# Weight pieces spread in exact proportion, lower halves placed a piece later, and the recurrence in three steps

### What does this kernel compute?

```python
def linear_of_norm(x, g, w):                 # every projection: rmsnorm, then a matmul
    return rmsnorm(x, g) @ w

# block 1: 32 heads in three mixers, then a gated feed-forward with a causal convolution
x = x + concat([dilated_mixer(pA), moba_mixer(qB, kB, vB), nsa_mixer(qC, kvC, gates)]) @ w_out
x = x + conv_ffn(rmsnorm(x), w_up, conv_w, conv_b, w_down)      # D_FF = 5632

# block 2: latent attention (16 heads, softmax over 192-wide scores) beside a gated recurrence
y_attn = mla_branch(c_q, c_kv, k_r) 
def rglru_branch(x_r, y_r):                  # 16 blocks of 128 channels
    xc = causal_conv4(x_r)
    r, i = sigmoid(xc @ w_rg_a + b_a), sigmoid(xc @ w_rg_x + b_x)
    log_a = -8 * r * softplus(-lru_lambda)
    a = exp(log_a)
    b = sqrt(1 - a * a) * (i * xc)           # the first position takes i * xc
    h = scan(h = a * h + b)
    return (h * gelu(y_r)) @ w_rnn_o
h = h + (g_attn * y_attn + g_rnn * y_rnn) @ w_out
h = h + peer_ffn(rms_norm(h))                # a gated mixture of 16384 experts, dense here
h = h + sigmoid(rms_norm(h) @ w_ple_gate) * (p @ w_ple_proj)
return rms_norm(h)
```

### Which lines change?

1. `weave` keeps the fillers left after each round at an exact share of the total, where it took a rounded-up share of what was left.
2. `place_loads` hands a buffer back before it places the next work, so that the upper half of the piece that will use it stands right after the piece that frees it. The lower half is a step of its own: at once in the first block's attention; from the feed-forward on one is held back to a later piece's take; in the second block's attention until the next step that is not a matmul group. The second form starts again after that stage.
3. The GELU of `y_r` and the recurrence are cut into steps that stand one and two pieces later. The square roots are made for two channel blocks in a row, and the product under the root is written with two operations instead of three, one of which was a reciprocal. The recurrence pairs are (0), (1, 2), ... (13, 14), (15).
4. In attention the reciprocal of the softmax sum is a step of its own (`shares`) right behind the step `front`; in the second block's attention a held lower half can stand between the two.
5. A branch of GpSimd for lower halves that no piece used is gone.

```diff
@@ linT
                 if kind in ("up", "xr"):
                     later(1, lambda: step("taps", L))
+                elif kind == "yr":
+                    later(1, lambda: step("yr2", L))
+                    later(2, lambda: step("yr3", L))
@@ weave
-        rounds = len(jobs) + lag + 1
+        rounds, total = len(jobs) + lag + 1, sum(f[1] for f in todo)
...
                 front(jobs[n])
+            if n < len(jobs):
+                step("shares", jobs[n])
             left = sum(f[1] for f in todo) + (now[0][1] if now[0] else 0)
-            advance(n, -(-left // (rounds - n)), False)
+            advance(n, left - total * (rounds - 1 - n) // rounds, False)
@@ recurrent
+        pair.append((j, sr.ap))
+        if j % 2 == 0 or j == 15:
+            later(1, lambda two=tuple(pair): step("rec2", two, a2, square_free))
+            later(2, lambda two=tuple(pair): step("rec3", two))
+            pair.clear()
@@ place_loads   (step("pace", 1) before the feed-forward, 0 before block 2, 1 after its attention)
+        held, most = [], None
+
+        def lows(left, need=-1):
+            while held and (len(held) > left or held[0] <= need):
+                p = pieces[held[0]]
+                raw_free[p["raw"]], raw_busy[p["raw"]] = ("lo", held[0]), False
+                made.append(("lo", held.pop(0)))
...
-                        made.append(("split", n["split"]))
-                        raw_free[p["raw"]], raw_busy[p["raw"]] = ("lo", n["split"]), False
+                        made.append(("hi", n["split"]))
+                        held.append(n["split"])
+                        if most is None:
+                            lows(0)
...
             if s[0] == "take":
                 if n["split"] <= n["take"]:
                     pump()
+                while n["split"] <= n["take"]:
+                    lows(len(held) - 1)
+                    pump()
                 n["take"] += 1
+                lows(most or 0, s[1])
             elif s[0] == "give":
-                pump()
                 p = pieces[s[1]]
                 if p["cut"]:
                     spl_free[p["spl"]], spl_busy[p["spl"]] = ("used", s[1]), False
                 else:
                     raw_free[p["raw"]], raw_busy[p["raw"]] = ("used", s[1]), False
+                pump()
+            elif s[0] == "pace":
+                most = s[1]
             else:
                 made.append(s)
+                if most == 0 and held and s[0] != "lin":
+                    lows(0)
+                    pump()
@@ vector_program, the recurrence
-                q.wait_ge(*done(("rec_t", j)))
-                e.tensor_scalar(z, w, 1.0, None, ALU.add).then_inc(*V.up())
-                q.wait_ge(*V.now())
-                e.reciprocal(z, z).then_inc(*V.up())
-                q.wait_ge(*V.now())
-                e.scalar_tensor_tensor(out=w, in0=w, scalar=0.5, in1=z, op0=ALU.mult, op1=ALU.mult
-                                       ).then_inc(*V.up(("rec_w", j)))
-                q.wait_ge(*done(("rec_s", j)))
...
+            elif k == "rec2":
+                _, two, a2, before = s
+                for x in before:
+                    q.wait_ge(*done(x))
+                for j, (_, r, w, _) in two:
+                    q.wait_ge(*done(("rec_a", j)))
+                    q.wait_ge(*V.now())
+                    e.scalar_tensor_tensor(out=a2, in0=r, scalar=0.25, in1=r, op0=ALU.mult, op1=ALU.mult).then_inc(*V.up())
+                    q.wait_ge(*V.now())
+                    e.scalar_tensor_tensor(out=w, in0=a2, scalar=0.25, in1=w, op0=ALU.add, op1=ALU.mult
+                                           ).then_inc(*V.up(("rec_w", j)))
+            elif k == "rec3":
+                for j, (xc, r, w, z) in s[1]:
+                    q.wait_ge(*done(("rec_s", j)))
+                    e.memset(w[:, 0:1], 0.5).then_inc(*V.up())
+                    q.wait_ge(*V.now())
+                    e.tensor_tensor(w, w, xc, ALU.mult).then_inc(*V.up())
...
```

More of the change, by code:

```diff
@@ L589, in program @@
     fence()
+    step("pace", 1)
     st.close()
@@ L654, in program @@
     n4 = scale(N4)["keys"]
+    step("pace", 0)
     step("fence", "block2")
@@ L728, in program @@
     step("lambda")
-    yt = [None] * 16
+    yt, pair = [None] * 16, []
+    square = SQ.next()
+    square_free = list(square.free)
+    a2, square.free = square.ap, [("rec_w", 15)]
     def recurrent(j):
@@ L802, in program @@
     weave(jobs, mla_front, mla_back, todo, 2)
+    flush()
     fence()
+    step("pace", 1)
     st2.close()
@@ L1450, in evac @@
                 e.activation(Y[:, n, :], L["u"], ACT.Square).then_inc(*A.up(("yr", n)))
-                q.wait_ge(*done(("yr2", n)))
-                e.activation(Y[:, n, :], Y[:, n, :], ACT.Tanh, scale=0.7978845608028654).then_inc(*A.up(("yr3", n)))
             elif kind == "sig":
@@ L1465, in scalar_program @@
             k = s[0]
-            if k == "split":
+            if k == "hi":
                 p = pieces[s[1]]
@@ L1572, in scalar_program @@
                              ).then_inc(*A.up(("rec_a", j)))
-                q.wait_ge(*done(("rec_w", j)))
-                e.activation(w, w, ACT.Sqrt).then_inc(*A.up(("rec_s", j)))
+            elif k == "rec2":
+                for j, (_, _, w, _) in s[1]:
+                    q.wait_ge(*done(("rec_w", j)))
+                    e.activation(w, w, ACT.Sqrt).then_inc(*A.up(("rec_s", j)))
+            elif k == "yr2":
+                y, n = Y[:, s[1]["n"], :], s[1]["n"]
+                q.wait_ge(*done(("yr2", n)))
+                e.activation(y, y, ACT.Tanh, scale=0.7978845608028654).then_inc(*A.up(("yr3", n)))
             elif k == "mla_o" and s[4] == "A":
@@ L1743, in vector_program @@
             k = s[0]
-            if k == "split":
+            if k == "lo":
                 p = pieces[s[1]]
@@ L1906, in vector_program @@
                     e.tensor_scalar(c[:, 3:4], c[:, 0:1], -scale, None, ALU.mult).then_inc(*V.up(("mx", id_)))
-                    q.wait_ge(*done(("e", id_, 0)))
-                    e.reciprocal(c[:, 7:8], c[:, 4:5]).then_inc(*V.up())
                 else:
@@ L1911, in vector_program @@
                                     ).then_inc(*V.up(("mx", id_)))
-                    q.wait_ge(*done(("e", id_, len(parts) - 1)))
+            elif k == "shares":
+                job = s[1]
+                parts, c, id_, nk = job["parts"], job["c"].ap, job["id"], (job["i"] + 1) * 128
+                q.wait_ge(*done(("e", id_, len(parts) - 1)))
+                if len(parts) == 1:
+                    e.reciprocal(c[:, 7:8], c[:, 4:5]).then_inc(*V.up())
+                else:
                     e.tensor_reduce(c[:, 7:8], c[:, 4:4 + len(parts)], AX, ALU.add).then_inc(*V.up())
@@ L1987, in vector_program @@
[L1987 to L1995, removed]
+            elif k == "yr2":
+                L = s[1]
+                y, n = Y[:, L["n"], :], L["n"]
+                q.wait_ge(*done(("yr", n)))
+                e.tensor_scalar(y, y, 0.044715, 1.0, ALU.mult, ALU.add).then_inc(*V.up())
+                q.wait_ge(*V.now())
+                e.tensor_tensor(y, y, L["u"], ALU.mult).then_inc(*V.up(("yr2", n)))
+            elif k == "yr3":
+                L = s[1]
+                y, n = Y[:, L["n"], :], L["n"]
+                q.wait_ge(*done(("yr3", n)))
+                e.scalar_tensor_tensor(out=y, in0=y, scalar=1.0, in1=L["u"], op0=ALU.add, op1=ALU.mult
+                                       ).then_inc(*V.up(("ev", L["id"], 0)))
+            elif k == "rec2":
+                _, two, a2, before = s
[14 more added lines that the diff above has]
+                    e.tensor_tensor(w, w, xc, ALU.mult).then_inc(*V.up())
+                    q.wait_ge(*V.now())
+                    e.tensor_tensor_scan(z, r, w, 0.0, ALU.mult, ALU.add).then_inc(*V.up())
+                    q.wait_ge(*V.now())
+                    e.scalar_tensor_tensor(out=Y[:, j, :], in0=Y[:, j, :], scalar=0.5, in1=z, op0=ALU.mult, op1=ALU.mult
+                                           ).then_inc(*V.up(("y", j)))
@@ L2089, in gpsimd_program @@
             k = s[0]
[L2090 to L2096, removed]
+            if k == "sq" and s[2]:
                 _, N, n, c, key, b, before = s
```

### Where does the old version spend its time?

The page is one execution under the profiler, slowest core; times in us unless marked ns, Lnnn a source line. Parts: engine busy times, 40 slices in busy tenths (PEclk is TensorE's granted clock), DMA queues, the critical chain, the costliest instruction groups (busy, mean ns, idle before and its releaser), DMA issues.

```text
span 4113.2 us, 67140 instructions
## 1 busy us (share of the span) xinstructions
PE 3928.4 (96%) x28266; PEld 3664.7 (89%) x28266; DVE 2532.6 (62%) x4344; ACT 1877.4 (46%) x2731; POOL 610.1 (15%) x474
## 2 busy tenths in 40 slices
PE   7999999999999988988999999999999999999998
PEld 7886889999999988887999999999999888888878
DVE  4454466666666677777555567777545455555565
ACT  3333345444444545555444444555444344444454
POOL 1000001000000120000000028888700000000011
PEclk9898999999999999999999999999999999999999
DMA  4432346666665554343656668888876677777744
GB/s 161 157 122 73 104 125 200 203 206 202 203 203 167 157 162 136 127 131 117 190 184 186 186 185 190 206 203 205 217 224 207 195 236 237 230 239 230 237 149 139
DMA packets 266414, 743.47 MB, mean 181 GB/s; under 512 B 60478, under 2 KB 87518, under 8 KB 265983
## 3 DMA queue, kind: packets, MB, share of 16 engines
q1 hardware_dynamic: 215422, 688.69, 54.0%
q0 software_dynamic: 50688, 50.49, 6.0%
HBM read 703.23 MB, written 35.83 MB: 180 GB/s over the span
## 4 chain that ended last, share of the span: by engine, by line
PE 76%; DVE 14%; ACT 6%; issue 2%; POOL 1%; DMA 0%; SPq 0%; DVEq 0%; ACTq 0%; POOLq 0%
PE ps L1192 51%; PE ps L1376 17%; DVE spl L1749 6%; ACT sph L1471 4%; PE ps L1201 2%; DVE t L1760 2%; PE ps L1301 1%; PE ps L1329 1%; DVE t L1671 1%; DVE t L1982 1%; PE ps L1311 1%; PE ps L1253 1%; POOL total L2102 1%; DVE t L1942 0%; ACT t L1550 0%
## 5 line engine op out<-in xcount | busy, mean ns | idle before, releaser
L1192 PE MATMUL ps<-hcat,sph 128*128 128x256 f32 x11840 | 2175.8, 286 | 64.7 <-DVE spl L1749 37.1
L1749 DVE TENSOR_TENSOR spl<-raw,sph 128x1024 fp32r<-128x1024 f32 (+2 forms) x1292 | 1543.8, 1197 | 1000.3 <-ACT sph L1471 999.0
L1192 PEld LDWEIGHTS ps<-hcat,sph 128*128 128x128 f32 x11840 | 1863.6, 194 | 90.4 <-DVE spl L1749 45.3
L1192 PE MATMUL ps<-hcat,spl 128*128 128x256 f32 x5920 | 1684.3, 285 | 0.0
L1471 ACT ACTIVATE sph<-raw 128x1024 fp32r<-128x1024 f32 (+2 forms) x1292 | 1315.2, 1025 | 797.5 <-PE ps L1192 530.2
L1192 PEld LDWEIGHTS ps<-hcat,spl 128*128 128x128 f32 x5920 | 1146.1, 194 | 0.0
L1192 PE MATMUL ps<-t,sph 128*128 128x256 f32 x3488 | 633.7, 284 | 32.2 <-DVE spl L1749 15.1
L1376 PE MATMUL ps<-sph,t 128*128 128x512 f32 x2048 | 646.2, 397 | 9.1 <-DVE t L2067 9.1
L1192 PEld LDWEIGHTS ps<-t,sph 128*128 128x128 f32 x3488 | 542.1, 191 | 40.0 <-DVE spl L1749 19.9
L1192 PE MATMUL ps<-t,spl 128*128 128x256 f32 x1744 | 493.2, 283 | 0.0
L1376 PEld LDWEIGHTS ps<-sph,t 128*128 128x128 f32 x2048 | 386.1, 189 | 102.8 <-DVE t L2067 9.3
(11 more groups left out here) (245 smaller groups left out, 2361.0 us busy)
## 6 DMA issues: line engine op xcount, KB each, us to landing
raw<-in_u_dense SPq DMA_DIRECT2D x256, 512.0 KB, 4.5
raw<-in_peer_v SPq DMA_DIRECT2D x256, 512.0 KB, 4.6
raw<-in_w_up SPq DMA_DIRECT2D x176, 512.0 KB, 4.3
raw<-in_w_down SPq DMA_DIRECT2D x80, 512.0 KB, 4.3
raw<-in_w_in SPq DMA_DIRECT2D x52, 512.0 KB, 4.1
gates_scratch<-t POOLq DMA_DIRECT2D x32, 512.0 KB, 2.9
raw<-in_w_xr SPq DMA_DIRECT2D x32, 512.0 KB, 4.1
raw<-in_w_yr SPq DMA_DIRECT2D x32, 512.0 KB, 3.9
```

The costliest lines, as they stand in the source:

```text
L1192: ins = e.matmul(o, lhsT=a[c][:, j * 128:(j + 1) * 128], rhs=L["x"][d][:, n, :], start=k0 + j + c + d == 0, stop=k0 + j == last and c == 1)
L1749: e.tensor_tensor(l[:, 0:p["n"]], raw_ap[p["raw"]][:, 0:p["n"]], h[:, 0:p["n"]].bitcast(fp32), ALU.subtract).then_inc(*V.up(("lo", s[1])))
```

### How fast was the old version?

| what | value |
|---|---|
| median of three runs | 4118.36 us |
| the profiled execution's own time, and its span | 4115.08 us, 4113.2 us |
| PE busy, DVE busy, ACT busy, POOL busy | 3928.4, 2532.6, 1877.4, 610.1 us |
| 0 to 560 us: first block's attention | from 200 to 300 us PE 100.00 of 100, from 300 to 400 us 97.58 at granted clock 0.80 |
| 600 to 1000 us: part of the feed-forward | PE 383.81 of 400 us, granted clock 0.99 |
| 1400 to 2000 us in six stretches: second block's attention and recurrence | PE 84.81, 87.40, 89.48, 91.00, 93.15, 83.85 of 100 us each; granted clock 0.93, 0.95, 0.91, 0.98, 1.00, 0.93 |
| 2000 to 2400 us: projections with nothing between | PE 400.00 of 400 us, granted clock 1.00 |

### Did it help?

New time over old: 1.0039, so close to no change.

| | before | changed |
|---|---|---|
| median of six runs each | 4121.82 us | 4133.92 us (4128.27 to 4135.68) |
| ratio | | 1.0039, 95% interval 1.0026 to 1.0052: slower by 0.4% |
| profiled span, granted clock | 4113.2 us, 0.974 | 4126.5 us, 0.971 |
| PE, DVE, ACT busy | 3928.4, 2532.6, 1877.4 us | 3928.6, 2439.9, 1879.9 us |
| first load of `w_up` (end of block 1's attention) | 623.6 us | 679.0 us |

What follows compares the result with a forecast made beforehand. The prediction took TensorE to bound the kernel nearly everywhere (3928.4 of 4113.2 us busy). Gains of 20 and 7 us in the second block's attention, 8 in the feed-forward and 5 in the first block's attention sum to 40: 4078 us, range 4045 to 4112.

Steps and rivals of the forecast that it cites:

- step on the first block's attention: First block's attention: little idle time left, but an even spread may lift the granted clock of 0.80; 5 us gained.
- adverse case: Upper half ahead of evacuations and exponentials in ScalarE's queue delays the attention chain: about 4140 us; slower overall 0.11.
- two terms: Slow outcome: 1 us lost at each of the 35 attention jobs' rounds, and the feed-forward's 22.3 us of waits doubled.
- term for the feed-forward: Feed-forward: TensorE waits 22.3 us for lower halves, which would find their input ready; 8 us back.
- term for the second block's attention: Second block's attention: 20 of 28 us of waits from VectorE's long steps back, plus 7 us from a better clock.

### Why was the prediction wrong?

The forecast was 4078 us, 40 us faster; measured were 4133.92 us against 4121.82 us, 12 us slower.

**The main cause.** The change places the upper half of a weight piece, and in the first block's attention its lower half with it, directly behind the piece that frees its buffer. An engine works through its list in order, so ScalarE stops at the upper half until TensorE has used up that piece and the load has landed, and VectorE stops behind it at the lower half. In an attention stage other work stands behind them, exponentials, scores and copies that TensorE needs next. From 40 to 620 us VectorE stood 224.4 us before lower halves, 111.8 us before the change. With the old placing put back in the first block's attention alone the kernel took 4055.43 us: the placing there costs 78 us. Up to the end of that stage this is 42 us more idle time of TensorE and 31 us of the same work done more slowly, since the granted clock was 0.90 in the changed kernel and 0.95 with the old placing. The rest of the change gives back about 66 us of the 78 against the kernel before (4121.9 - 4055.4), and the difference is the loss that was measured.

The Trainium skill says in "TensorE: Matmul & The Clock Gate", section "Step-by-step: what each phase is for", that TensorE is the only engine that reorders, and that for weight loads only. The trace agrees for ScalarE: a GELU whose input was ready at 95.5 us began at 105.39 us, behind two upper halves whose loads were late, and TensorE stood 10.20 us for it, against 0.30 us in the kernel before.

**The step on the first block's attention failed.** The prediction saw little idle time there and a low clock, and put 5 us of gain on it. It read how much idle time the stage had before, and not how much the new order could make. The loss was 55.4 us up to the first `w_up` load, 15.4 us of it before the first attention job. The even spread alone does what was forecast, and more: under the old placing it brought 14 us (4069.2 to 4055.4 us), with the granted clock from 360 to 400 us at 0.96 where it had been 0.53. Under the new placing the same spread costs 18 us (4116.2 to 4133.9 us): there TensorE's busy time up to the end of the stage stayed at 591 us, so nothing was won by the clock, and its idle time rose from 74.7 to 88.4 us. That more jobs then have a piece, and so a stop, beside them would explain it, but this was only argued.

**The adverse case was named, and rated too low.** The prediction described this very mechanism, an upper half ahead of the exponentials in ScalarE's queue, priced it at 4140 us with the feed-forward's waits doubled, and gave slower 0.11. That 4140 us lies near the measured 4134 us is luck: its two terms, 35 and 22 us on 4118 us, make 4176 us, and 4140 us comes out only if some 35 us of gain are left in, of which it says nothing; and the feed-forward's waits did not double but vanished. Its size was too small for the first block, 35 us where 47 to 78 us were measured, and it named the wrong engine as the chief carrier. When the lower half was held back to a later piece from the start, with the upper half left where the change puts it, the kernel took 4076.77 us. So 57 of the 78 us went with the lower half that stood at once behind, at which VectorE waited for an upper half not yet begun, and 21 us stayed with the early upper half. (The held lower half also gives its load buffer back later; that share was not parted.)

**The term for the feed-forward was mis-sized.** 8 us were forecast out of 22.3 us of waits for lower halves. With the old placing put back there, in a kernel that has it in the first attention too, the time rose by 35.5 us. The stage got 32.8 us shorter in the changed kernel: TensorE's idle time in it fell from 34.3 to 11.6 us, and its busy time from 775.7 to 766.4 us. Two things were missed: the waits went nearly to nothing (1.8 us left), since VectorE's own waits for upper halves, 209.7 us before, all but vanished; and the sum counted the waits of TensorE alone, where another 9 us came from the same matmuls done faster, at a granted clock of 1.00 instead of 0.99. Here the upper half may stop ScalarE for longer (355.0 us in the changed kernel, 130.9 us before). That little stands behind it that TensorE needs soon is the likely reason; no run tested it.

**The term for the second block's attention was too large and had the wrong reason.** 27 us were forecast. Between the first loads of `w_cq` and `w_ga` 13.8 us came, but 62 matmuls of that stretch had moved behind its end; from the first `w_cq` load to the end of the kernel it is 9.3 us. The waits for VectorE's long steps fell only from 28.3 to 22.5 us. The prediction credited the cutting of the recurrence into spread steps; with the steps taken at once and one root at a time, the two-operation product kept, the stretch from `w_cq` to `w_ga` took 450.2 us against 456.2 us. So the spreading and the pairing of the square roots, taken together, were not the source. The prediction also had VectorE wait for a table load of 1.28 us in the recurrence step that it looked at. Two rows of that step in the kernel before show otherwise:

```profile
1710.94 0.42 ACT L1574 ACTIVATE t<-t 128x256 f32<-128x256 f32 x1 [0.67 <-DVE t L1984]
1711.42 0.06 DVE L1987 MEMSET t<- 128x1 f32 x1 [0.52 <-ACT t L1574]
```

The load had ended at 1710.26 us, beside the reciprocal, which ran until 1710.44 us. ScalarE then waited 0.67 us for VectorE, and VectorE 0.52 us for the square root itself. What is left as a source is the removed reciprocal (1.75 us each), the exact spread and the placing of this stage; no run parted them, and it stays open.

Of the table loads the Trainium skill says in "ScalarE: Activation LUTs", section "What ACT_TABLE_LOAD costs", that a switch takes 1283 ns for the load and about 1380 ns of drain beside it. By that, the seven loads saved would be worth 19 us of ScalarE's time as an estimate. The trace agrees on the load (1283 ns) but shows no drain: an upper half ended at 104.08 us, the load ran from 104.09 to 105.37 us, and the GELU began at 105.39 us. Seven loads are 9 us of ScalarE, which was busy 46% of the span.

### What carries over to other kernels?

Placing work on an in-order engine at the moment its buffer is handed back can save waits where the engine has nothing else that is urgent, and costs them where it has. Here the early upper half with its lower half held back was worth 33 to 35 us in the feed-forward and cost 21 us in the attention; with the lower half at once behind it, it cost 47 to 78 us in the attention. Judge such an edit stage by stage, by what stands behind the new wait in each engine's queue and not by the idle time before, and ask it of the second engine too that waits for the first. A total that moved by 0.4% hid stages that moved by +55 and -33 us. The issue times of the first load of each stage part them, if the matmuls between the marks are counted beside them.

### What did the runs show of the hardware that was not expected?

The granted clock fell to half while TensorE's records were nearly full. From 360 to 400 us of the run with the old placing and the old spread in the first block's attention TensorE is shown busy 38.38 of 40 us, with 110 matmuls in it, and the clock granted is 0.53; with the exact spread, 230 matmuls, weight pieces among them, and 37.54 us busy it was 0.96. The busy share of the page therefore does not tell which of the two clock levels a stretch ran at. The smaller count does not tell why, since the matmuls themselves took longer: one that multiplies by the attention weights took 437 ns on average in the first stretch and 286 ns in the second.
